# Split last tile and square, and fp32r statistics matmuls, in three LayerNorm gaps of a decoder step

**Profiler page.** How to read it: one execution, slowest core, us unless ns; L and a number is a source line. 1 busy time by engine, 2 the same in 40 slices (tenths; PEclk the granted TensorE clock), 3 DMA queues, 4 the chain that set the end, 5 groups by cost and what they waited for, 6 DMA issues and landing times.

```text
span 1338.3 us, 25534 instructions
## 1 busy us (share of the span) xinstructions
PE 1328.1 (99%) x10598; PEld 1314.2 (98%) x10598; DVE 900.6 (67%) x1195; ACT 670.8 (50%) x901; POOL 40.5 (3%) x74
## 2 busy tenths in 40 slices
PE   8999999999999999999999999999999999999998
PEld 8999999999999999999999999999999999999997
DVE  5555658588865885554686556586997568755545
ACT  5444446546444674444474444465554456644433
POOL 0100000000100010000000000000001000000000
PEclk9999999999999999999999999999999999999999
DMA  7755455764756555555546554547556564655551
GB/s 250 225 174 172 142 174 162 235 218 158 268 184 192 179 190 181 172 172 167 176 162 198 174 170 140 182 160 251 174 199 225 179 194 138 199 174 174 167 174 60
DMA packets 71974, 243.70 MB, mean 182 GB/s; under 512 B 8128, under 2 KB 8144, under 8 KB 71632
## 3 DMA queue, kind: packets, MB, share of 16 engines
q1 hardware_dynamic: 65376, 219.31, 51.3%
q0 software_dynamic: 5936, 22.01, 4.5%
q10 hardware_dynamic: 576, 1.18, 0.3%
HBM read 238.97 MB, written 3.50 MB: 181 GB/s over the span
## 4 chain that ended last, share of the span: by engine, by line
PE 97%; DVE 2%; issue 1%; DMA 0%; ACT 0%; DVEq 0%; ACTq 0%
PE ps L512 31%; PE ps L513 31%; PE ps L514 31%; PE ps L756 1%; PE ps L749 1%; PE ps L741 1%; PE ps L772 1%; DMA raw<-in_ffn_wg 0%; DVE wlo L1162 0%; PE ps L544 0%; PE ps L609 0%; PE ps L545 0%; PE ps L549 0%; PE ps L763 0%; DVE tiles L1373 0%
## 5 line engine op out<-in xcount | busy, mean ns | idle before, releaser
L512 PE MATMUL ps<-tiles,whi 128*128 128x288 f32 (+2 forms) x3232 | 934.8, 289 | 0.4 <-DVE tiles L1373 0.2
L514 PE MATMUL ps<-tiles,wlo 128*128 128x288 f32 (+2 forms) x3232 | 932.8, 289 | 0.0
L513 PE MATMUL ps<-tiles,whi 128*128 128x288 f32 (+2 forms) x3232 | 930.7, 288 | 0.0
L1162 DVE TENSOR_TENSOR wlo<-raw,whi 128x1024 fp32r<-128x1024 f32 (+1 forms) x448 | 507.0, 1140 | 273.9 <-ACT whi L851 268.7
L851 ACT CAST whi<-raw 128x1024 fp32r<-128x1024 f32 (+1 forms) x446 | 436.9, 985 | 431.5 <-PE ps L514 413.2
L512 PEld LDWEIGHTS ps<-tiles,whi 128*128 128x128 f32 x3232 | 605.0, 187 | 3.1 <-issue 1.8
L513 PEld LDWEIGHTS ps<-tiles,whi 128*128 128x128 f32 x3232 | 604.9, 187 | 0.3
L514 PEld LDWEIGHTS ps<-tiles,wlo 128*128 128x128 f32 x3232 | 604.8, 187 | 0.0
L1234 DVE SCALAR_TENSOR_TENSOR pool<-pool,ps 128x576 f32<-128x576 f32 x41 | 30.9, 753 | 50.4 <-ACT pool L890 50.4
L890 ACT ACTIVATE pool<-ps 128x576 f32<-128x576 f32 x41 | 26.7, 650 | 71.7 <-PE ps L514 71.7
L1162 DVE TENSOR_TENSOR tiles<-pool,tiles 128x576 fp32r<-128x576 f32 (+4 forms) x64 | 52.2, 822 | 0.5
(11 more groups left out here) (213 smaller groups left out, 664.2 us busy)
## 6 DMA issues: line engine op xcount, KB each, us to landing
raw<-in_w_in SPq DMA_DIRECT2D x96, 512.0 KB, 4.2
raw<-in_ffn_wu SPq DMA_DIRECT2D x88, 512.0 KB, 3.9
raw<-in_ffn_wg SPq DMA_DIRECT2D x86, 512.0 KB, 3.6
raw<-in_ffn_wd SPq DMA_DIRECT2D x80, 512.0 KB, 3.7
raw<-in_w_o SPq DMA_DIRECT2D x16, 512.0 KB, 4.2
raw<-in_ffn_wd SPq DMA_DIRECT2D x16, 256.0 KB, 2.7
raw<-in_w_k_mem SPq DMA_DIRECT2D x8, 512.0 KB, 4.6
raw<-in_w_v_mem SPq DMA_DIRECT2D x8, 512.0 KB, 3.8
```

The lines of the kernel that those rows point to most:

```text
L512: mm(out, wh, mh, start=start, stop=False)
L513: mm(out, wh, ml, start=False, stop=False)
L514: return mm(out, wl, mh, start=False, stop=stop)
L1162: return v.tensor_tensor(out, full, high.bitcast(F32), sub)
```

**Timings so far.**

| what | value |
|---|---|
| time before, median (range of 3) | 1339.38 us (1338.61 to 1340.2) |
| the profiled execution's own time | 1340.06 us |
| its span in the profile | 1338.3 us |
| busy: TensorE matmul / VectorE / ScalarE | 99% / 67% / 50% of the span |
| granted TensorE clock, mean | 0.999 of full speed |
| chain that ended last, by engine | PE 97%, DVE 2%, issue 1% |

**Task.**

```python
def _layernorm(x, g, b):
    mu = jnp.mean(xf, axis=-1, keepdims=True)
    var = jnp.mean(jnp.square(xf - mu), axis=-1, keepdims=True)
    y = (xf - mu) * lax.rsqrt(var + LN_EPS) * g + b
...
def _layer(...):
    x = _layernorm(DN_ALPHA * x + 0.5 * _swiglu(x, ffn1_wg, ffn1_wu, ffn1_wd), ln1_g, ln1_b)
    m, ... = _mixer(x, ...)
    x = _layernorm(DN_ALPHA * x + m, ln2_g, ln2_b)
    x = _layernorm(DN_ALPHA * x + 0.5 * _swiglu(x, ffn2_wg, ffn2_wu, ffn2_wd), ln3_g, ln3_b)
```

**Modification.** In gaps 0, 2 and 3 (`WHOLE`), ScalarE now also writes the high parts of the last tile and of its square, VectorE subtracts them from the full values to get the low parts, and TensorE takes all statistics as fp32r matmuls: four for the sum of the earlier tiles and four for the last tile, each against `ones_r`. The plain square is still written, and VectorE reads it. In these three gaps the statistics stood behind tile 0 of the early block (`behind` 0) and now stand behind tile 2. Gap 1 keeps its form and place, and gaps 4 and 5 are as before.

```diff
--- before.py
+++ after.py
@@ -44,6 +44,8 @@
 HL = ([place(8 + k, 2) for k in range(4)] + [place(12 + k // 3, k % 3) for k in range(4)] + [place(14 + k, 1) for k in range(4)]
       + [place(13, 1), place(13, 2)] + [place(18 + k // 3, k % 3) for k in range(6)] + [place(16, 2), place(17, 2)])
 GROUPS = 20
+END_HI, END_LO = [place(14, 2), place(15, 2)], [place(16, 2), place(17, 2)]
+WHOLE = (0, 2, 3)
 
 
 def halves(K):
@@ -298,6 +300,7 @@
         centred, normed, y_last = sem("centred"), sem("normed"), sem("y_last")
         fill_out = sem("fill_out")
         ones_ready, sum_hi, sum_lo = sem("ones_ready"), sem("sum_hi"), sem("sum_lo")
+        end_hi, end_lo = sem("end_hi"), sem("end_lo")
         minus_ready, centred_psum = sem("minus_ready"), sem("centred_psum")
         gy_hi, gy_ready, scaled_first, first_ready = (
             sem("gy_hi"), sem("gy_ready"), sem("scaled_first"), sem("first_ready"))
@@ -626,6 +629,20 @@
                     if t == 0:
                         i.then_inc(tile_done, 1)
 
+                def whole_stats():
+
+                    pe.wait_ge(ones_ready, 1)
+                    pe.wait_ge(sum_lo, 2 * parted.index(q) + 2)
+                    for kind in range(2):
+                        out = ps[:, 4 + kind, 0:T]
+                        mm(out, ones_r[:, :], strewn(SUM_HI, kind), start=True, stop=False)
+                        mm(out, ones_r[:, :], strewn(SUM_LO, kind), start=False, stop=False)
+                    for kind in range(2):
+                        pe.wait_ge(end_lo, 2 * WHOLE.index(q) + kind + 1)
+                        out = ps[:, 4 + kind, 0:T]
+                        mm(out, ones_r[:, :], strewn(END_HI, kind), start=False, stop=False)
+                        mm(out, ones_r[:, :], strewn(END_LO, kind), start=False, stop=True).then_inc(stats_psum, 1)
+
                 def split_stats():
 
                     pe.wait_ge(drained, n + 1)
@@ -667,7 +684,7 @@
                                start=False, stop=True).then_inc(centred_psum, 1)
                     return
                 if fills:
-                    early_block(n + 1, q, blocks, split_stats, 2 if ln == 1 else 0)
+                    early_block(n + 1, q, blocks, whole_stats if q in WHOLE else split_stats, 2)
                 else:
                     early_block(n + 1, q, blocks, stats, 0)
                 if fills:
@@ -968,6 +985,9 @@
                     if more:
                         hi(n + 2, 0)
                     act.wait_ge(drained, n + 1)
+                    if q in WHOLE:
+                        s_.copy(strewn(END_HI, 0), chunks(y[:, KD - 1, :])).then_inc(end_hi, 1)
+                        s_.activation(strewn(END_HI, 1), chunks(y[:, KD - 1, :]), ACT.Square).then_inc(end_hi, 1)
                     s_.activation(sq[:, 1, :], y[:, KD - 1, :], ACT.Square).then_inc(sq_ready, 1)
                     if more:
                         gained(l, ln, KD - 1)
@@ -1344,6 +1364,14 @@
                         dve.wait_ge(sum_hi, 2 * parted.index(q) + 2)
                         dve.wait_ge(summed, 8 * q + 8)
                         rest(strewn(SUM_LO, 0, 2), chunks(sums[:, :, 0, :]), strewn(SUM_HI, 0, 2)).then_inc(sum_lo, 2)
+                    if q in WHOLE:
+                        for kind, tile in enumerate((y[:, KD - 1, :], sq[:, 1, :])):
+                            dve.wait_ge(end_hi, 2 * WHOLE.index(q) + kind + 1)
+                            if kind == 0:
+                                dve.wait_ge(drained, n + 1)
+                            else:
+                                dve.wait_ge(sq_ready, 5 * q + 5)
+                            rest(strewn(END_LO, kind), chunks(tile), strewn(END_HI, kind)).then_inc(end_lo, 1)
                     if more:
                         lo(n + 2, 0)
                         dve.wait_ge(drained, n + 1)
```

**After the run.** Change in run time: +0.20%.

| what | before | after |
|---|---|---|
| median, same chip, 22 runs each | 1339.34 us (1338.61 to 1340.49) | 1341.84 us (1340.94 to 1343.59) |
| ratio | | 1.0020, 95% interval 1.0014 to 1.0026 |
| span of the profiled execution | 1338.3 us | 1341.8 us |
| busy: TensorE / VectorE / ScalarE | 1328.1 / 900.6 / 670.8 us | 1328.6 / 902.6 / 672.9 us |
| TensorE's waits for `wlo` in the normed blocks | none | 2.8 us, 4 times |

The kernel became 2.5 us slower, 0.2%. The first reading is TensorE's list of waits over the whole program (line waited for, us in total, times, longest). The second row shown, waits for the low parts of weights, is new: in the kernel before TensorE waited for a low part only once, for 0.8 us, in the program's first block.

The account below looks back on a forecast made before the run. TensorE, busy in 99% of the span, was taken to bound the kernel; its 2.6 us saving would turn into waits for VectorE, ending the gaps 1.5 us later in all: 1340.9 us, between 1337.4 and 1342.8.

Parts of the forecast that it names:

- The saving on TensorE: Eight short statistics matmuls, hardly waiting behind the third tile, save TensorE 1.0, 0.8 and 0.8 us in the three gaps.
- VectorE's delay: Two added VectorE subtractions start the variance about 1.3 us later in the first gap and 1.0 in the others.
- The slack: Low part of the first normed block's second half of weights was done 0.6 us before TensorE wanted it.
- The sum: The saving turns into a wait and the three gaps end later by 0.7 + 0.4 + 0.4 = 1.5 us.
- The strongest other way: Both subtractions fit into VectorE's room and the slack, so 2.6 us or somewhat more stays: 1336.6 us.

**Why the prediction was right in kind and somewhat small in size.**

The kernel took 1341.84 us; the forecast was 1340.9 us, between 1337.4 and 1342.8. The main cause: in the changed kernel the end of a gap is set by VectorE's chain. It leads from the residual of the last tile (the addition that completes y) over the variance (VectorE's first operation on the finished statistics) to the low parts of the weights of the normed block (first_of_x), with short waits for ScalarE in it. Before, TensorE's own work set the end, and this chain had about 0.4 us to spare. The change moved the variance from 3.01 to 4.10 us behind the residual in the first gap, and from 2.74 to 3.84 us in the two others. The low part of the normed block's second half of weights then came later than TensorE did, which waited 0.82 us for it in each of the three gaps. In the four kernels whose variance came 0.59 to 1.31 us later than before, the normed block ended 16.51 to 16.55 us behind the start of the variance in each of the three gaps, though TensorE's statistics differed among them in form and place. In the kernel before and in the one with both parts undone it was 16.79 us or more: there TensorE's own work ended last.

- **The saving on TensorE.** Forecast 1.0, 0.8 and 0.8 us; the early block ended 0.98, 0.72 and 0.75 us earlier behind the residual (8.11 to 7.13, 7.85 to 7.13, 7.87 to 7.12 us). Right. But only 0.43 us of it is the form; the rest, 0.29 to 0.55 us, the later place gave back alone, of which TensorE's list of waits names only the 0.18 us for the square. The Trainium skill, page "FP8 and Floating Point Precision", section "TensorE Precision Notes", says that true FP32 takes four passes through the array. The trace agrees in price: 0.49 us from one fp32 matmul to the next against 0.13 us for one in fp32r.
- **VectorE's delay.** Forecast 1.3 us in the first gap and 1.0 in the others; measured 1.09, 1.10 and 1.09 us. That is two subtractions, about 0.4 us from each to the next operation, and one or two waits of 0.29 us for ScalarE ahead of them, in the first gap less the 0.28 us that the variance had waited there before.
- **The slack.** This is how far the normed block's low part could slip before TensorE waited. Forecast 0.6 us in each gap; measured 0.40, 0.41 and 0.44 us, the block's end before (19.94, 19.68 and 19.71 us) less the start of the variance (3.01, 2.74 and 2.74 us) and the 16.53 us that follow it. This term was mis-sized: I compared the end of the low part with TensorE's need, and left out what TensorE loses at the wait. Its matmul started 0.05 us behind the end of the low part (229.28 to 229.33 us), and was followed by the next after 0.24 instead of 0.13 us: 0.16 of the 0.2 us.
- **The sum.** Forecast +1.5 us (0.7 + 0.4 + 0.4). Measured at the end of the normed block +0.68, +0.67 and +0.64 us, 1.99 us in all; the stretch from the residual of gap 0 to that of gap 4, which encloses the three gaps, grew by 2.29 us, and the medians by 2.5 us (interval of the ratio 1.0014 to 1.0026). In the first gap 0.7 us came true by luck: delay and slack were both put 0.2 us too high. The two later gaps were underrated, by the slack and by 0.1 us of delay. Of the other 0.3 us of the stretch, 0.1 us lies between the residuals of gaps 1 and 2, where nothing was changed; the same piece differs by up to 0.13 us among the six profiled kernels. The rest was not traced to a place.
- **The strongest other way**, that VectorE has room for the subtractions and 2.6 us stay, did not come about: VectorE had 0.40 to 0.44 us of room in a gap, and the delay was 1.1 us.
- **What the prediction did not name:** the later place of the statistics is a second cause, and enough alone. In the kernel before with only that place changed, and nothing added, the variance came 4.04 us behind the residual and the kernel took 1342.96 us against 1340.07. The changed kernel with the early place put back took 1341.80 us, since the subtractions still held the variance at 4.10 and 3.84 us; without the subtractions but in the late place it took 1341.69 us, with the variance at 3.60 us. Only with both undone was it back at 1340.30 us. (The kernels without the subtractions leave the low parts out and take the high parts twice.) The two causes overlap rather than add: over the same stretch the early place with subtractions costs 2.26 us, the late place without them 1.32 us, both 2.29 us, neither 0.30 us.
- **Why the kernel with both undone won nothing:** with the short statistics in the early place TensorE reached them before the low part of the earlier tiles' sum was there, and waited 1.9 us in the three gaps. So its early block ended 7.98, 8.08 and 7.95 us behind the residual, where the kernel before had 8.11, 7.85 and 7.87 us.

**What to carry to other kernels.**

Where an engine that is busy 99% of the time runs filler work across a dependency gap, find the chain that ends the gap and measure its slack before shortening the filler: here the slack was 0.4 us, so by that reckoning a saving of 1.0 us in a gap could not have paid in full. Moving an operation back in TensorE's order spared TensorE a wait here and still cost 1.03 to 1.31 us at the variance that needed its result; the chain behind a moved operation has to be priced as well. Two changes that delay the same start hide each other, so undo them singly and together.

**What the runs showed of the hardware.**

TensorE lost time at its restarts: behind the 0.82 us waits of the changed kernel the first fp32r matmul is recorded with 0.40 us instead of 0.29, and the next starts 0.24 us later instead of 0.13. Behind the waits at the statistics of the kernel with the early place put back it is 0.37 to 0.40 us, and the next starts 0.20 to 0.24 us later. ScalarE's start on one early parameter load moved by up to 1.85 us between the profiled executions (18.28 to 20.13 us). In five of the six kernels the residual of gap 0 followed it by 192.30 to 192.39 us, so the shift went through whole; in the kernel with the late place alone it followed by 193.00 us, which was not traced. A difference of two spans should therefore be taken between marks behind it.
